# Three transfers issued in an earlier stage, and each pair's first four attention scores between the halves of its value projection

## The diff under test

The pooling stage's three weight tiles are loaded during attention, once the last pair's projection has ended, into the buffers of the attention weights; the recurrence's first weights, which use the same buffers, are loaded once the pooling stage's projections have ended. The first piece of the output weights is loaded during the recurrence, into part of the normed input, used for the first four products, and loaded again into its own place for the rest, behind the others and behind the transposed input. In attention the scaling of the former pair moves from ahead of v to ahead of k, the four first scores go between the two halves of v, and the copy of the second half and the transposes of v go among the steps, the transposes into banks 4 and 5.

```diff
+    wo_first, wo_first_in = hT[:, 0, :], sem("wo_first_in")
+    lpw = dict(zip(("p1", "p0", "lr"), (rww[n] for n in "rkv")))
...
@@ attention, transfers
+            sp.wait_ge(Ta.sem, Ta.at("v1", PAIRS - 1))
+            for n, c0 in zip(lpw, (POOLC + P, POOLC, LOWR)):
+                sp.dma_start(lpw[n][:], f["w_in"][0].rearrange("(p k) n -> p k n", k=DK)[:, :, c0:c0 + P])\
+                  .then_inc(lpw_in[n], 16)
...
@@ attention, ScalarE
-                    if n == "v":
+                    if n == "k":
                         act.wait_ge(Va.sem, Va.at(f"mixed{NH - 1}", i, 1))
                         head_rms(act, a, Ta)
-                    for h in range(NH):
+                    for h in range(NH if n != "v" else 1):
...
-                for h in range(NH):
-                    act.wait_ge(Ta.sem, Ta.at(f"vt{h}"))
-                    a(nc.scalar.activation(vtok[:, 4 * h:4 * h + 4, :],
-                                           bank[h][:].rearrange("p (k t) -> p k t", k=4), ACT.Copy), f"vt{h}")
+
+                def value_rows():
+                    for h in range(NH):
+                        act.wait_ge(Ta.sem, Ta.at(f"vt{h}"))
+                        a(nc.scalar.activation(vtok[:, 4 * h:4 * h + 4, :],
+                                               bank[4 + h][:].rearrange("p (k t) -> p k t", k=4), ACT.Copy), f"vt{h}")
...
+                    if st == 2:
+                        act.wait_ge(Ta.sem, Ta.at("v1"))
+                        a(nc.scalar.activation(a_["v"][:, HALF:T], bank[proj["v"] + 1][:], ACT.Copy), "v1")
                     if st >= 2:
                         weigh(st - 2)
+                    if st == 3:
+                        value_rows()
...
@@ attention, TensorE
                 for n in names:
                     pe.wait_ge(w_in[n], 16 * (i + 1))
-                    if n == "v":
+                    if n == "k":
                         pe.wait_ge(zeroed, 2)
                         head_sums(t, pe, lambda g: Sa.at(f"osq{g}", i, 1))
+                    for h in range(NH if n != "v" else 1):
+                        project(n, h)
...
+                pe.wait_ge(Sa.sem, Sa.at("k1"))
+                for st in range(4):
+                    score(st)
+                project("v", 1)
+                for x in range(2, NS + 4, 2):
+                    if 4 <= x < NS:
+                        pe.wait_ge(Sa.sem, Sa.at(f"att{x - 3}"))
                         for e in range(2):
...
+                            score(x + e)
+                    if x == 4:
+                        pe.wait_ge(Sa.sem, Sa.at("vt1"))
                     for st in (x - 2, x - 1):
...
                         t(last, f"acc{st}")
+                    if x == 2:
+                        value_rows()
...
@@ pooling stage, transfers
-            for n, c0 in zip(tiles, (POOLC + P, POOLC, LOWR)):
-                sp.dma_start(w[n][:], f["w_in"][0].rearrange("(p k) n -> p k n", k=DK)[:, :, c0:c0 + P])\
-                  .then_inc(w_in[n], 16)
...
-            load_rwkv(sp, 0)
...
+            sp.wait_ge(Tl.sem, Tl.at("lr1"))
+            load_rwkv(sp, 0)
...
@@ recurrence, transfers
+            sp.wait_ge(Tr.sem, Tr.at("g_1", PAIRS - 1))
+            sp.dma_start(wo_first, f["w_out"][0][KORDER[0] * P:(KORDER[0] + 1) * P, :]).then_inc(wo_first_in, 16)
...
@@ output projection
-            for k in KORDER:
+            for k in KORDER[1:]:
                 sp.dma_start(wo[:, k, :], f["w_out"][0][k * P:(k + 1) * P, :]).then_inc(wo_in[k], 16)
             sp.dma_start(xT.rearrange("p k t -> p (k t)"), xTd).then_inc(xT_in, 16)
+            k = KORDER[0]
+            sp.dma_start(wo[:, k, :], f["w_out"][0][k * P:(k + 1) * P, :]).then_inc(wo_in[k], 16)
...
+                rows_ = wo_first if n < 4 and k == KORDER[0] else wo[:, k, :]
...
-                pe.wait_ge(wo_in[k], 16)
+                if x == 0:
+                    pe.wait_ge(wo_first_in, 16)
+                else:
+                    pe.wait_ge(wo_in[k], 16)
```

More of the change, by code:

```diff
@@ L176, in build @@
     lr = at_ctx(rwin, "lr", [P, T])
+    KORDER = [k for k in range(DK) if k != PAIRS - 1] + [PAIRS - 1]
+    wo_first, wo_first_in = hT[:, 0, :], sem("wo_first_in")
+    lpw = dict(zip(("p1", "p0", "lr"), (rww[n] for n in "rkv")))
+    lpw_in = {n: sem(f"lp_w{n}_in") for n in lpw}
     early = ExitStack()
@@ L607, in t, with project @@
                     Ta.step(name)
+                def project(n, h):
+                    for k in range(DK):
+                        if n == "q" and h == 0:
+                            pe.wait_ge(shifted, k + 1)
+                        last = nc.tensor.matmul(bank[proj[n] + h][:], w[n][:, k, :], hT[:, k, h * HALF:(h + 1) * HALF],
+                                                start=(k == 0), stop=(k == DK - 1))
+                    t(last, f"{n}{h}")
                 for n in names:
                     pe.wait_ge(w_in[n], 16 * (i + 1))
-                    if n == "v":
+                    if n == "k":
@@ L612, in _, with value_rows @@
                         pe.wait_ge(zeroed, 2)
                         head_sums(t, pe, lambda g: Sa.at(f"osq{g}", i, 1))
+                    for h in range(NH if n != "v" else 1):
+                        project(n, h)
+                def value_rows():
+                    pe.wait_ge(Sa.sem, Sa.at("v1"))
                     for h in range(NH):
[L615 to L634, removed]
+                        for q in range(4):
+                            last = nc.tensor.transpose(bank[4 + h][:, q * P:(q + 1) * P],
+                                                       a_["v"][:, (4 * h + q) * P:(4 * h + q + 1) * P], ident[:])
@@ new lines, in value_rows, with score @@
+                        t(last, f"vt{h}")
+                def score(st):
+                    e, g, j = steps[st]
+                    lo, hi, diag = cols(g, j)
+                    hd = slice(C * e, C * e + C)
+                    t(nc.tensor.matmul(bank[st % 4][:, lo:hi], a_["k"][hd, j * P:(j + 1) * P],
+                                       a_["q"][hd, g * HALF + lo:g * HALF + hi], start=True, stop=True,
+                                       skip_group_check=True), f"z{st}")
+                pe.wait_ge(Sa.sem, Sa.at("k1"))
@@ L675, in build @@
         tiles = ["p1", "p0", "lr"]
-        w = {n: at_ctx(s, f"lp_w{n}", [P, DK, P]) for n in tiles}
+        w, w_in = lpw, lpw_in
         u = {n: at_ctx(s, f"lp_u{n}", [P, T + 16]) for n in tiles}
@@ L688, in build @@
         Tl, Vl, Sl, Pl = phase("lowpool")
-        w_in = {n: sem(f"lp_w{n}_in") for n in tiles}
         c_in = sem("lp_c_in")
@@ L1301, in build @@
         xT_in = sem("op_xT_in")
-        KORDER = [k for k in range(DK) if k != PAIRS - 1] + [PAIRS - 1]
         x1rows = [hT[:, 4 * g:4 * g + 4, :].rearrange("t i (p j) -> t j i p", j=DK) for g in range(2)]
@@ L1364, in product @@
                 j, h = divmod(n, 2)
-                return nc.tensor.matmul(bank[n % 4][:], wo[:, k, j::DK], mixT[:, k, h * HALF:(h + 1) * HALF],
+                rows_ = wo_first if n < 4 and k == KORDER[0] else wo[:, k, :]
+                return nc.tensor.matmul(bank[n % 4][:], rows_[:, j::DK], mixT[:, k, h * HALF:(h + 1) * HALF],
                                         start=(k == KORDER[0]), stop=(k == KORDER[-1]))
@@ L1382, in _ @@
                 if n == 4:
+                    pe.wait_ge(wo_in[KORDER[0]], 16)
                     rows(pe, t, 0)
```

## The program it belongs to

```python
h = rms_norm(x) * (1.0 + sc_m) + sh_m
proj = h @ w_in_l
...
def stick_breaking_attention(q, k, v):
    for i in range(S // SB_BLOCK):
        z = einsum('bqhd,bkhd->bhqk', q[:, q0:q1], k[:, :q1]) * scale
        valid = arange(q0, q1)[:, None] > arange(q1)[None, :]
        log_not = where(valid, log_sigmoid(-z), 0.0)
        suffix = cumsum(log_not, axis=3, reverse=True) - log_not
        att = where(valid, exp(log_sigmoid(z) + suffix), 0.0)
        outs.append(einsum('bhqk,bkhd->bqhd', att, v[:, :q1]))
...
mixed = concatenate([rw_out, sb_out, pool_out], axis=-1)
x = x + gt_m * (mixed @ w_out[l])
```

## The kernel as it stood

| What | Value |
|---|---|
| Time, median of 3 | 1987.62 us |
| Profiled execution: its own time, span | 1986.86 us, 1984.8 us |
| TensorE matmuls busy | 1830.5 us (92%) |
| VectorE, ScalarE, GpSimd busy | 783.7, 850.5, 377.1 us |
| Mean granted TensorE clock | 0.966 |
| q, k, v projections of attention (L619), one pass of 128x512 | 592 ns median |
| TensorE idle before L637 (scores), for ScalarE's weights, 100 to 820 us | 10.7 us, 17 times |
| TensorE idle before L745 (pooling stage), for a transfer | 2.5 us, once |

### Its profile

One profiled execution on the slowest core, in us unless ns is written; L12 is line 12 of the kernel. 1 busy time (PEld: TensorE's weight loads), 2 busy tenths in 40 slices (PEclk: granted clock), 3 DMA queues, 4 the chain that ended last, 5 costly groups with the idle time before them and its releaser, 6 DMA issues. The chain is left out here.

```text
span 1984.8 us, 38817 instructions
## 1 busy us (share of the span) xinstructions
PE 1830.5 (92%) x12344; PEld 910.0 (46%) x12345; DVE 783.7 (39%) x1391; ACT 850.5 (43%) x1125; POOL 377.1 (19%) x561
## 2 busy tenths in 40 slices
PE   4989898899989999999998899999999999999990
PEld 4434343356567557767644533333333333333330
DVE  5852515545546554621377222222222222222224
ACT  4352534324234333412340255555555555555553
POOL 1030302111101111100022222222222222222220
PEclk7999999989999999999899999999999999999996
DMA  9900100300100100060130678999999999999957
GB/s 386 348 9 0 32 0 0 67 0 2 31 6 3 35 1 3 3 250 0 69 122 23 271 240 271 326 335 338 338 337 341 354 364 341 334 327 330 330 149 275
DMA packets 112546, 346.96 MB, mean 175 GB/s; under 512 B 15040, under 2 KB 36928, under 8 KB 109888
## 3 DMA queue, kind: packets, MB, share of 16 engines
q1 hardware_dynamic: 91072, 282.13, 38.2%
q0 software_dynamic: 19584, 60.31, 12.8%
q10 hardware_dynamic: 1792, 3.17, 0.4%
HBM read 298.92 MB, written 57.67 MB: 180 GB/s over the span
## 5 line engine op out<-in xcount | busy, mean ns | idle before, releaser
L2114 PE MATMUL bank<-mixed,ex_xT 128*64 128x512 f32 x1056 | 467.3, 595 | 1.4 <-ACT ex_xT L2171 1.4
L2116 PE MATMUL bank<-ex_wgu,ex_xT 128*64 x1056 | 467.3, 595 | 0.0
L2149 ACT ACTIVATE mixed<-ex_wgu 128x2048 f32 x134 | 255.3, 1906 | 58.5 <-DVEq L2218 58.5
L2114 PEld LDWEIGHTS bank<-mixed,ex_xT 128*64 128x64 f32 x1056 | 139.2, 137 | 271.6 <-issue 263.7
L2129 PE MATMUL bank<-mixed,ex_hidT 128*64 128x512 f32 x536 | 244.3, 598 | 2.8 <-ACT mixed L2154 2.8
L2132 PE MATMUL bank<-ex_wd,ex_hidT 128*64 x536 | 244.3, 598 | 0.0
L2231 DVE TENSOR_TENSOR ex_sig<-ex_sig,bank 128x256 f32<-128x256 f32 x66 | 27.8, 421 | 476.2 <-ACT ex_sig L2181 476.2
L2064 POOL DMA_INDIRECT ffn_rows<-mixed,ex_tok_out x67 | 107.0, 1597 | 563.4 <-DVE mixed L2246 524.3
L2181 ACT ACTIVATE ex_sig<-bank 128x256 f32<-128x256 f32 x66 | 25.3, 384 | 308.8 <-PE bank L2116 308.8
L2246 DVE SCALAR_TENSOR_TENSOR mixed<-bank,ex_wt,hT 128x512 f32<-128x512 f32 x134 | 100.6, 751 | 134.4 <-PE bank L2132 133.5
L2116 PEld LDWEIGHTS bank<-ex_wgu,ex_xT 128*64 128x64 f32 x1056 | 139.2, 137 | 0.0
(11 more groups left out here) (512 smaller groups left out, 3040.3 us busy)
## 6 DMA issues: line engine op xcount, KB each, us to landing
ex_wgu<-in_w_exp_gu SPq DMA_DIRECT2D x64, 2048.0 KB, 9.9
ex_wd<-in_w_exp_down_rows SPq DMA_DIRECT2D x64, 1024.0 KB, 10.6
ada_late<-in_w_ada SPq DMA_DIRECT2D x8, 2048.0 KB, 7.5
wada<-in_w_ada SPq DMA_DIRECT2D x8, 1024.0 KB, 10.1
ex_wgu<-ffn_rows SPq DMA_DIRECT2D x16, 512.0 KB, 9.3
h_rows<-ex_wgu SPq DMA_DIRECT2D x9, 512.0 KB, 3.1
hT<-in_x SPq DMA_DIRECT2D x8, 512.0 KB, 7.1
x_transposed<-mixed SPq DMA_DIRECT2D x1, 4096.0 KB, 16.4
```

Source lines behind the costliest of these rows:

```text
L2114: nc.tensor.matmul(bank[2 + q % 2][HB:P, :], xbT[q % 2][:, k, HB:P], b_gu[:, k * GU:(k + 1) * GU], start=(k == 0), stop=(k == DK - 1))
L2116: last = nc.tensor.matmul(bank[2 + q % 2][0:HB, :], xbT[q % 2][:, k, 0:HB], wgu[:, bass.ds(slot, 1), k, :].rearrange("p b n -> p (b n)"), ...
L2149: nc.scalar.activation(b_gu[:, h * KH * GU:(h + 1) * KH * GU], wgu[:, bass.ds(slot, 1), h * KH:(h + 1) * KH, :].rearrange("p b k n -> p (b ...
```

## A guess before measuring

TensorE was taken to bound the kernel at attention and the heads of the pooling stage and output projection. Gains of 8.6 - 0.5 + 2.5 + 2.3 = 12.9 us, plus 0.7 for the clock, gave 1974.0 us, range 1969.5 to 1980.0.

## Timing with the edit

Run time went down by 0.85%.

The changed kernel takes 1970.53 us (median), against 1988.48 for the kernel before in runs beside it: a ratio of 0.9915, 95% interval 0.9901 to 0.9929, so 16.9 us faster by the ratio (0.0085 x 1988.48; 14.1 to 19.7 by the interval). One of its six executions took 2404.4 us at a mean granted clock of 0.74, against 0.967 or 0.968 in the others, and the ratio leaves it out. The profiled execution took 1970.77 us, with a span of 1968.8, 16.0 less than before.

What follows compares the result with a forecast made beforehand.

Steps and rivals of the forecast that it cites:

- the seams: Between value projection and third pair of scores, second and third pair of heads: scores start 4.3 us earlier each, 8.6 together.
- the transfers: Heads of pooling stage and output projection: the moved transfers take away waits of 2.48 and 2.33 us.
- the clock: Whole kernel: fewer idle gaps may keep TensorE's granted clock up, put at 0.7 us.
- the way from the end of the projection half to the third scores: Seam of a pair: two short accumulations, value copy, transposes and second score's weights take some 2.4 us.
- the first pair gains nothing: First pair of heads: VectorE, busy until its first clamp at 97.82 us, leaves no gain; 0.5 us charged for value copies.
- later transfers cost nothing: Recurrence: first weights issued near 420 us, wanted at 438; output projection: reloaded weights land before the fifth product; no cost.
- The slower case: Second half of each value projection at half clock: 6.9 us more three times against 13.6 saved, 1994.7 us; slower: 0.02.

## Looking back

### Why the prediction was right

The prediction was 1974.0 us, range 1969.5 to 1980.0, with a gain of 13.6 us; measured were 1970.53 us and, in the profile, a gain of 16.0. Its mechanism held: shorter waits on TensorE moved all that follows. But it sized the seams, the transfers and the clock too small, and luck had a part in the total, as 1.1 us were lost again in a stretch that it does not name.

- **Main cause: four early scores and late value rows empty TensorE's waits at the seam of the second and third pair.** Attention takes its heads in three pairs; the seam is the stretch between a pair's value projection and its run of attention steps. Before, TensorE waited 0.69, 1.30, 1.28 and 0.74 us between the end of the second pair's value projection and its third pair of scores; after, 0.24. With the reordering of attention alone, attention ended at 364.55 us in place of 374.82 and the kernel took 1977.17 us against 1987.56 (ratio 0.9954, interval 0.9938 to 0.9970). Both halves of it count: with the scores early but the value rows left behind the projection, a pair gained 3.0 us, with both it gained 5.6.

- **The seam was sized at 4.3 us and gave 5.62.** One mis-sized step is the way from the end of the projection half to the third scores: taken as some 2.4 us, it measured 1.94, and up to there the seam gave 4.86 us. The larger part is the clock: it was a term of 0.7 us for the whole kernel, and it is that much at each of the two seams. With extra matmuls put into the waits of the kernel before, the granted clock from 209 to 213 us, behind the seam, was 1.00 and not 0.50, and the stretch from the third to the fourth pair of scores took 4.34 us and not 5.09, with more work done; each of the two pairs gained 0.76. That is 4.86 + 0.75 = 5.61 of 5.62. The rule of the Trainium skill, "TensorE: Matmul & The Clock Gate", section "What's actually happening", that "the default state is throttled, and activity releases the throttle", agrees with the run with extra matmuls.

- **That the first pair gains nothing was right, for the reason given: VectorE is busy too long.** VectorE sums conditioning rows and does the head scaling until 97.4 us, so TensorE stood 5.04 us and the pair lost 0.6 us, where the prediction had charged 0.5. Counted from its first accumulation (the matmul that needs VectorE's first softplus) it lost 1.0 (59.68 against 58.64 us to the next pair), the slow matmuls behind the wait among it: the same eight transposes took 1.97 us there and 1.09 in the second pair. With two of VectorE's sums cut to 8 columns in both kernels, the change gained 2.6 us in the first pair and 13.8 in attention, where it had lost 0.6 and gained 10.6.

- **The moved transfers, counted as their two waits of 2.48 and 2.33 us: the place was right, the size too small.** The waits are gone. The two stages became shorter by 3.73 and 2.73 us in the changed kernel, 6.46 in place of 4.8, and by 5.36 and 4.43 with the transfers alone moved, there in an execution 8.6 us faster than the median of its kernel. What exceeds the waits is matmuls that ran at another clock. Behind the first wait the clock had been 0.72 (380 to 386 us), and it was 1.00 there with the transfers alone moved. But the wait is not shown to be what dropped it: in the changed kernel, without it, the clock was 0.50 from 366 to 368 us, and the head sums that open the pooling stage took 3.04 us in place of 1.96. And 1.0 of the 3.73 us lies in the small matmuls at the end of that stage and behind them (11.47 us, before 12.46), which is no gain of the transfers as far as is known: with the reordering alone, transfers as before, this end took 9.77. By total time, the transfers added to the reordering take the ratio from 0.9954 to 0.9915.

- **That later transfers cost nothing was right.** The recurrence's three weight tiles were issued from 410.4 us on and landed 4.6 to 6.7 us after their issue, the first use being at 425.74; the recurrence took 411.94 us, before 411.98.

- **The slower case did not occur.** It had the clock at half through the second half of each value projection; that half took 6.97 us in the second pair (195.84 to 202.81), the length of a half at full clock.

Open is what took back 1.1 us behind the output projection in the one profile of the changed kernel. In the profiles of four other kernels that do the same work there, the stretch was between 0.1 us shorter and 1.8 longer than in the kernel before, so it may be no more than the scatter of single executions; this was not tried. Open is also what sets where the low clock falls at the head of a stage.

### What to carry to other kernels

Where TensorE waits for a chain of short steps on other engines, issue what starts that chain ahead of the last long matmul group, and put what only later steps need (here the value rows) among those steps; each half brought about half of the gain. Before counting such a gain, ask in every repetition whether the other engine is free when the early work is ready: in the first of three it was not, and the gain became a wait. Price a wait on TensorE at its length and what the clock takes behind it: here 0.75 us behind some 4 us of scattered waits. At the head of a stage do not count on such an extra: the matmuls behind each wait of some 2.4 us took 1.8 and 1.9 us longer than in one execution without the waits, but other kernels had the low clock there with no wait for a transfer.

### What the runs showed of the hardware that had not been expected

- Extra matmuls whose results nobody reads, put into four waits of 0.69 to 1.30 us, made the stretch behind them faster: 4.34 us against 5.09, granted clock 1.00 against 0.50, so at 2.4 and not 1.2 GHz.
- Where the low clock falls depends on more than the code of the stage. At the head of the pooling stage the granted clock was 1.00 in all two-microsecond windows with the transfers alone moved, 0.73 and 0.50 in the changed kernel (364 to 368), and 0.50 from 364 to 374 with the reordering alone; the same four head-sum matmuls took 1.95, 3.04 and 3.75 us. The Trainium skill, "TensorE: Matmul & The Clock Gate", section "What's actually happening", says that one and the same kernel starts with a different number of slow matmuls from run to run. These three traces are of three kernels and lie later in the program, so they do not show that; but executions of one kernel do differ: in 30 of the kernel before, the mean granted clock went from 0.959 (the slowest, 1992.48 us) to 0.968 (the fastest, 1981.16 us).
- A stage whose matmuls no kernel changed, the recurrence, differed by up to 7.4 us between profiles (407.94 to 415.36). So a difference of a few microseconds is read from the stage where the edit lies and not from the whole span, and a length from a single execution is still uncertain by the clock.
